# The smallest router group in native fp32, in two column tiles of TensorE

### Which function is being tuned?

```python
D_MODEL, SEQ, N_EXPERTS, N_GROUPS, EXPERTS_PER_GROUP, D_EXPERT = 1024, 256, 16, 4, 4, 512

def grouped_moe(h, router_w, router_b, w_gate, w_up, w_down):
    ...
    g_sel = jnp.argmax(grp_score, axis=-1)
    tok = jnp.arange(T)
    local = lax.top_k(biased[tok, g_sel], TOP_K)[1]
    expert = g_sel[:, None] * EXPERTS_PER_GROUP + local
    w = aff[tok[:, None], expert]
    w = w / jnp.sum(w, axis=-1, keepdims=True)
    ...
    def expert_block(args):
        xb, e = args
        hid = jax.nn.silu(xb @ w_gate[e]) * (xb @ w_up[e])
        return hid @ w_down[e]

    ys = lax.map(expert_block, (xs, blk_expert)).reshape(P, D)
    out = jnp.zeros((T, D), ys.dtype).at[tok_buf].add(ys * w_buf[:, None].astype(ys.dtype))
```

### Which lines change?

Window 4 is laid out as 64 seats, held twice (columns 0 to 63 and 64 to 127). Its gate, up and down products are plain fp32 matmuls of the unsplit weights straight from the ring slot, with 64 stationary columns and 256 moving columns each (512 each in the down products of the first three rounds); the two halves of the output columns go to partitions 0 to 63 and 64 to 127 of PSUM, two column tiles of TensorE. For these experts (every fourth) ScalarE and VectorE split neither the weights nor the gathered tokens nor the hidden features. The evictions of that window read half as many columns, there are two turns of its hidden features in place of four, and at the end of the stage its sums are returned with products over 64 partitions each.

```diff
+        small_hidden = nc.alloc_sbuf_tensor_at("small_hidden", [P, 2 * T], F32, offset=hh_addr)
...
+        def unsplit(q):
+
+            return q % 4 == 3
+
+        def unsplit_until(n):
+
+            return sum(PIECE0[s] + moe_index(which, q, half) <= n
+                       for s, (name, _, _) in enumerate(STAGES) if name == "moe"
+                       for q in range(E) if unsplit(q) for which in "gud" for half in range(2))
...
-        x4 = [bigr[:, 4096 + 1024 * i:5120 + 1024 * i].rearrange("p (k t) -> p k t", k=KT) for i in range(2)]
+        x4 = big[:, 4096:5120].rearrange("p (k t) -> p k t", k=KT)
...
             def split_in(n):
-                pe.wait_ge(split, n + 1)
+                pe.wait_ge(split, n + 1 - unsplit_until(n))
...
                             n = n0 + moe_index(which, q, half)
-                            split_in(n)
+                            if unsplit(q):
+                                piece_in(n)
+                            else:
+                                split_in(n)
...
-                                    last = three(psum[:, banks[w == 1], :], window_x(w, kt),
-                                                 both(piece, slice(0, P), i, slice(0, FE)), kt == 0, kt == KT - 1)
+                                    if w < 4:
+                                        last = three(psum[:, banks[w == 1], :], window_x(w, kt),
+                                                     both(piece, slice(0, P), i, slice(0, FE)), kt == 0, kt == KT - 1)
+                                    else:
+                                        for c in range(2):
+                                            seats = slice(HALF * c, HALF * (c + 1))
+                                            last = mm(psum[seats, banks[0], 0:256], x4[:, kt, seats],
+                                                      slot(n, GUM)[:, i, 256 * c:256 * (c + 1)], kt == 0, kt == KT - 1)
...
                 def last_down():
...
-                    for side in range(2):
-                        for f in range(4):
-                            if side == 0:
-                                split_in(n + f // 2)
-                            last = three(psum[:, YA[0] + side, :], both(h, slice(0, P), slice(f * P, (f + 1) * P)),
-                                         both(parts(n + f // 2, DN), slice(0, P), f % 2,
-                                              slice(side * 512, (side + 1) * 512)), f == 0, f == 3)
...
+                    for part in range(2):
+                        for f in range(4):
+                            if part == 0:
+                                piece_in(n + f // 2)
+                            last = small_down(h, slot(n + f // 2, DN), f, slice(256 * part, 256 * (part + 1)), YA[0] + part)
...
+                def small_down(h, piece, f, at, bank):
+
+                    c0 = f % 2 * P + f // 2 * HALF
                     for side in range(2):
+                        last = mm(psum[HALF * side:HALF * (side + 1), bank, at], h[:, c0:c0 + HALF],
+                                  piece[:, f % 2, 512 * side + at.start:512 * side + at.stop], f == 0, f == 3)
+                    return last
...
                                 f = 2 * half + i
+                                if w == 4:
+                                    last = small_down(small_hidden, slot(n, DN), f, slice(0, 512), YA[0])
+                                    continue
...
-                        for f in range(4):
+                        for f in range(4 if w < 4 else 2):
                             last = pe.transpose(psum[:, UA[w == 1], f * P:(f + 1) * P], h[:, f * P:(f + 1) * P], ident)
...
                 def high_of(m):
-                    if m < len(order_):
+                    if m < len(order_) and not unsplit(order_[m][2]):
                         high_part(n0 + m, DN if order_[m][1] == "d" else GUM)
...
                 def low_of(m):
-                    if m < len(order_):
+                    if m < len(order_) and not unsplit(order_[m][2]):
                         low_part(s, n0 + m, DN if order_[m][1] == "d" else GUM)
...
                 def hidden_low(q):
                     for w in windows_of(q):
+                        if w == 4:
+                            dve.wait_ge(moe_turned, b0 + block_of(q, w) + 1)
+                            dve.wait_ge(piece_used, n0 + moe_index("d", q - 1, 1) + 1)
+                            dve.tensor_copy(small_hidden[:, 0:FE // 2], psum[:, UA[0], 0:FE // 2]).then_inc(moe_low, 1)
+                            continue
...
-                    at = slice(512 * side, 512 * side + 512)
+                    at = slice(256 * side, 256 * side + 256)
...
-                    tt(onehot[:, t], spread(iota, 1, WINDOWS), spread(seats[:, t], 2, P), ALU.is_equal)\
+                    tt(onehot[:, t, 0:4], spread(iota, 1, 4), spread(seats[:, t, 0:4], 2, P), ALU.is_equal)\
                         .then_inc(slots_set, 1)
+                    tt(onehot[:, t, 4].rearrange("p (h j) -> p h j", h=2), spread(iota[:, 0:HALF], 1, 2),
+                       spread(spread(seats[:, t, 4], 1, HALF), 1, 2), ALU.is_equal).then_inc(slots_set, 1)
```

More of the change, by code:

```diff
@@ L67 @@
 BLOCKS = 20
+HALF = P // 2
 def bucket_table(max_distance, distances):
@@ L178, in build @@
         hT = [sb(f"hT{i}", [P, 2, T]) for i in range(2)]
+        hh_addr = -(-nc.sbuf_base // 32) * 32
         hh = [sb(f"hh{i}", [P, 2, T], F32R) for i in range(2)]
@@ L894, in gather_parts @@
                 return x23, 2, 2, (2, 3, 6, 7), 2
-            return x4, 4, 1, (4, 0), 4
+            return (x4, None), 4, 1, (4, 0), 4
         def window_x(w, kt):
-            (hi, lo), first, _, _, _ = gather_parts(0 if w < 2 else 1 if w < 4 else 2)
+            (hi, lo), first, _, _, _ = gather_parts(0 if w < 2 else 1)
             return [a[:, kt, (w - first) * P:(w - first + 1) * P] for a in (hi, lo)]
@@ L1364, in gather @@
                     pe.wait_ge(rows_low, 2 * k + 2)
-                    pe.wait_ge(slots_set, 2 * k + 2)
+                    pe.wait_ge(slots_set, 4 * k + 4)
                 for j, bank in enumerate(banks):
                     if part == 1:
-                        pe.wait_ge(gather_low, gather_count(k, 0, j))
+                        pe.wait_ge(gather_low, 8 * k + j + 1)
                     elif part == 2:
@@ L1399, in gate_up @@
                                     if q == 0:
-                                        pe.wait_ge(gather_low, gather_count(k, 0, 3))
-                                    elif q in (1, 3):
-                                        pe.wait_ge(gather_low, gather_count(k, 2, q // 2))
+                                        pe.wait_ge(gather_low, 8 * k + 4)
+                                    elif q == 1:
+                                        pe.wait_ge(gather_low, 8 * k + 8)
+                                        pe.wait_ge(gather_high, gather_count(k, 2, 0))
+                                    elif q == 3:
+                                        pe.wait_ge(gather_high, gather_count(k, 2, 1))
                                     if before(q, w) >= 0:
@@ L1418, in last_down @@
                     q, w = E - 1, WINDOWS - 1
-                    n, h = n0 + moe_index("d", q, 0), [a[0][:, :, :].rearrange("p f t -> p (f t)") for a in (hh, hl)]
+                    n, h = n0 + moe_index("d", q, 0), small_hidden
                     pe.wait_ge(moe_low, b0 + BLOCKS)
                     pe.wait_ge(moe_added, a0 + BLOCKS - 1)
-                    for side in range(2):
-                        for f in range(4):
-                            if side == 0:
-                                split_in(n + f // 2)
-                            last = three(psum[:, YA[0] + side, :], both(h, slice(0, P), slice(f * P, (f + 1) * P)),
-                                         both(parts(n + f // 2, DN), slice(0, P), f % 2,
-                                              slice(side * 512, (side + 1) * 512)), f == 0, f == 3)
[L1429 to L1432, removed]
+                    for part in range(2):
[3 more added lines that the diff above has]
+                            last = small_down(h, slot(n + f // 2, DN), f, slice(256 * part, 256 * (part + 1)), YA[0] + part)
+                            if part == 1 and f % 2:
+                                last.then_inc(piece_used, 1)
+                        if part == 0:
+                            last.then_inc(half_down, 1)
+                def small_down(h, piece, f, at, bank):
+                    c0 = f % 2 * P + f // 2 * HALF
+                    for side in range(2):
+                        last = mm(psum[HALF * side:HALF * (side + 1), bank, at], h[:, c0:c0 + HALF],
+                                  piece[:, f % 2, 512 * side + at.start:512 * side + at.stop], f == 0, f == 3)
+                    return last
                 def down(q):
@@ L1475, in give_back_last @@
                     w = WINDOWS - 1
-                    for side in range(2):
```

(40 more changed lines are left out.)

### What did one profiled run look like?

The page is one execution under the profiler, slowest core; times in us unless marked ns, Lnnn a source line. Parts: engine busy times, 40 slices in busy tenths (PEclk is TensorE's granted clock), DMA queues, the critical chain, the costliest instruction groups (busy, mean ns, idle before and its releaser), DMA issues.

```text
span 2397.7 us, 30740 instructions
## 1 busy us (share of the span) xinstructions
PE 2161.2 (90%) x12998; PEld 1889.5 (79%) x12998; DVE 1708.5 (71%) x1355; ACT 1079.3 (45%) x1128; POOL 710.4 (30%) x353
## 2 busy tenths in 40 slices
PE   6997977998999897899898869999998877999996
PEld 6896967998999896899796758777777566877775
DVE  5898436998899576799725567777773456777876
ACT  4433455334433454433334345565552334555654
POOL 2899101996899000599500000000000000000000
PEclk9998988999999897999899879999998778999998
DMA  9786614786787551778652046788774104877873
GB/s 324 264 272 210 203 54 148 265 272 229 255 263 230 168 176 62 239 258 275 182 164 82 1 158 247 279 281 302 266 253 139 36 18 158 300 256 286 314 256 131
DMA packets 281913, 495.96 MB, mean 207 GB/s; under 512 B 11816, under 2 KB 167576, under 8 KB 281616
## 3 DMA queue, kind: packets, MB, share of 16 engines
q1 hardware_dynamic: 257952, 410.20, 51.0%
q0 software_dynamic: 23552, 82.75, 10.1%
q10 hardware_dynamic: 272, 1.05, 0.1%
HBM read 486.57 MB, written 12.10 MB: 208 GB/s over the span
## 4 chain that ended last, share of the span: by engine, by line
PE 76%; DVE 12%; DMA 5%; ACT 4%; issue 3%; DVEq 0%; ACTq 0%; SPq 0%
PE psum L923 74%; DVE low L1892 3%; DMA ring<-in_moe_w_up 3%; DVE nrm L1892 2%; ACT wh L1545 2%; DMA ring<-in_ffn_w_up 2%; PE psum L983 1%; DVE hl L1892 1%; PE psum L1139 1%; DVE xl L1892 1%; DVE aux L1892 0%; DVE hh L2021 0%; DMA ring<-in_moe_w_down 0%; DVE nrm L1958 0%; DVE nrm L1966 0%
## 5 line engine op out<-in xcount | busy, mean ns | idle before, releaser
L1892 DVE TENSOR_TENSOR low<-ring,wh 128x2048 fp32r<-128x2048 f32 x386 | 1080.0, 2818 | 345.8 <-ACT wh L1545 345.3
L1545 ACT ACTIVATE wh<-ring 128x2048 fp32r<-128x2048 f32 x386 | 734.0, 1907 | 694.5 <-PE psum L923 274.9
L923 PE MATMUL psum<-xh,wh 128*128 128x256 f32 x1832 | 521.1, 284 | 11.0 <-DVE low L1892 7.4
L923 PE MATMUL psum<-xl,wh 128*128 128x256 f32 x1832 | 520.6, 284 | 0.0
L923 PE MATMUL psum<-xh,low 128*128 128x256 f32 x1832 | 518.1, 283 | 0.0
L723 POOL TENSOR_TENSOR big<-big 128x1024 f32<-128x1024 f32 x144 | 376.4, 2614 | 11.3
L923 PEld LDWEIGHTS psum<-xh,wh 128*128 128x128 f32 x1832 | 352.6, 192 | 16.4 <-issue 8.2
L923 PEld LDWEIGHTS psum<-xl,wh 128*128 128x128 f32 x1832 | 350.6, 191 | 1.5
L923 PEld LDWEIGHTS psum<-xh,low 128*128 128x128 f32 x1832 | 351.0, 192 | 0.0
L923 PE MATMUL psum<-wh,xh 128*128 128x256 f32 (+5 forms) x864 | 277.0, 321 | 12.5 <-DVEq L626 5.8
L923 PE MATMUL psum<-wh,xl 128*128 128x256 f32 (+5 forms) x864 | 275.8, 319 | 0.0
(11 more groups left out here) (326 smaller groups left out, 2491.9 us busy)
## 6 DMA issues: line engine op xcount, KB each, us to landing
ring<-in_moe_w_gate SPq DMA_DIRECT2D x64, 1024.0 KB, 5.2
ring<-in_moe_w_up SPq DMA_DIRECT2D x64, 1024.0 KB, 5.3
ring<-in_moe_w_down SPq DMA_DIRECT2D x64, 1024.0 KB, 5.0
big<-in_ada_w POOLq DMA_DIRECT2D x48, 1024.0 KB, 8.1
ring<-in_ffn_w_gate SPq DMA_DIRECT2D x44, 1024.0 KB, 5.4
ring<-in_ffn_w_up SPq DMA_DIRECT2D x44, 1024.0 KB, 5.7
ring<-in_ffn_w_down SPq DMA_DIRECT2D x44, 1024.0 KB, 6.0
ring<-in_mlstm_w_in SPq DMA_DIRECT2D x16, 1024.0 KB, 5.6
```

Of the source, the lines that this page charges most:

```text
L923: return pe.matmul(out_, lhsT, rhs, start=start, stop=stop, **kw)
L1545: act.activation(wh[n % PARTS][:, 0:w], ring[n % RING][:, 0:w], ACT.Copy).then_inc(high, 1)
L1892: return dve.tensor_tensor(out_, a, b, op)
```

### What were the times without the change?

| | before |
|---|---|
| median of 3 runs | 2402.5 us (2398.89 to 2406.62) |
| the profiled execution's own time | 2399.52 us |
| its span in the profile | 2397.7 us |
| PE busy | 2161.2 us (90%) |
| DVE busy | 1708.5 us (71%) |
| ACT busy | 1079.3 us (45%) |
| DMA | 495.96 MB, mean 207 GB/s |
| chain that ended last | PE 76%, DVE 12%, DMA 5%, ACT 4%, issue 3% |

### What was predicted before the run?

The prediction took TensorE to set the pace in the expert stages; 3.7 us a round, 30 us over eight rounds, plus some 3.5 us at each of two stage ends, gave 37 us less: 2365 us, between 2342 and 2390.

### What happened to the run time?

The edit saved 0.59% of the run time.

The changed kernel takes 2387.03 us (median of 5 runs, 2381.17 to 2391.78), the kernel before 2400.45 us beside it (5 runs, 2397.52 to 2406.62). The ratio is 0.9941, with a 95% interval of 0.9923 to 0.9959: faster by 13.4 us, where 37 us were forecast. The profiled execution took 2391.78 us, its span 2390.0 us.

What follows compares the result with a forecast made beforehand.

Steps and rivals of the forecast that it cites:

- TensorE sets the pace of the round: In the router's expert stages, TensorE is busy for 86.14 us of a four-group round of 88.70 us, DMA engines for 0.79.
- A K step falls from 0.71 to 0.46 us: Smallest group: two native fp32 products of 0.23 us, one after the other, replace three matmuls per K step, 0.25 us less.
- The forecast's rival: Column tiles overlap, a step costs 0.23 us, the next transfer binds, about 1 us more per round: 2357 us, chance a quarter.
- The wait of 1.6 us before the small group's up products goes: Before the smallest group's up products, TensorE's 1.6 us wait for split weight pieces goes, since nothing is split there.
- New waits take back 3.9 us a round: TensorE waits 2.9 us for the next down pieces and loses 1.0 us at the next group's up products.
- the 2.9 us of the estimate: Before the next down products, TensorE waits about 2.9 us for their pieces, as gate and up are shorter.
- that 1.0 us: At the next group's up products, 1.0 us of the down products' gain is lost to waiting.
- At each stage's end 3.5 us go: At each stage's end a low part of 2.20 us goes and the halves shrink: some 3.5 us, twice.
- the 3.7 us of the last round: Net gain put on every round, the last included: 4.0 + 1.6 + 2.0 - 2.9 - 1.0 = 3.7 us.
- the sum of a middle round: Gate and up 4.0, wait 1.6, down 2.0, less new waits of 2.9 and 1.0: 3.7 us gained a round.

### Why the change gained a third of what was forecast

The forecast was 2365 us, 37 us below the time before; the change took 2387.03 us, 13.4 us below it. The direction held, but only through the last round of each stage; in the middle rounds, where a gain was forecast too, time was lost.

**The main cause.** Natively in fp32 the smallest group needs less of TensorE, but it falls into a stretch in which the DMA engines were nearly full already: the 1 MB weight pieces of the three smaller groups follow each other there through a ring of five slots (in the kernel before, the DMA share was 0.94 there, at 341 GB/s). The saved time came back as waits for split pieces, with a DMA share of 1.00 and 1.03 in them, and after the waits TensorE's clock was at 0.65 and 0.50. With half the bytes of every expert piece the change was worth 40.5 us (2378.04 to 2337.51 us) in place of 13.4 us. With all bytes, but unused filler products on TensorE in the two waits of a round, the changed kernel took 2374.44 us, 12.6 us less than without them, at a clock of 1.00 behind the waits: that is what the whole clock gives back, net of the fillers. With fillers that give TensorE back about the time that the change saves in the first three rounds of a stage, and the slots released at the old pace, it took 2371.29 us, 15.7 us less than the change; this run holds the clock up too, and what its pace adds to that is not shown. As the changed kernel stands, TensorE's saved time in those rounds did not merely earn nothing, it cost.

**Point by point.**

- *TensorE sets the pace of the round.* This held before (86.14 of 88.70 us busy), but it was the reading that misled: the round is a mean of parts with different loads. In the part of the smaller groups TensorE and the DMA engines were both near their limits; the DMA share of 0.79 over the whole round hid that. With half the bytes the kernel before took 85.7 us a round with TensorE busy throughout.
- *A K step falls from 0.71 to 0.46 us.* The size was right by luck, through two errors that cancel. The forecast took 16 records in 3.64 us for 16 products of 0.23 us, and the two column tiles as one after the other. A native fp32 product leaves two records, so those were 8 products of 0.455 us; and the changed kernel's 16 gate products, two for a step, took 3.63 us, so the two tiles work at the same time: 3.63/8 = 0.454 us a step. The Trainium skill, "TensorEngine Tiling (Array Packing)", Key Properties, says that different tiles can run matmuls in parallel; this trace agrees with it, since pairs take as long as one product. The forecast's rival, that the tiles overlap and a step costs 0.23 us, had the overlap right and the price wrong, from the same misread row.
- *The wait of 1.6 us before the small group's up products goes.* It did: that wait is in none of the rounds after.
- *New waits take back 3.9 us a round.* Too small. The wait before the third group's down products, right behind the small group's gate and up products, was 2.2 to 3.9 us in the first three rounds of a stage, near the 2.9 us of the estimate, but the one before the second group's up products grew from about 1 to about 4 us (3.97 to 4.48), 3 us more where 1.0 us was put. The work of TensorE beside the transfer became 0.9 us shorter, which is that 1.0 us; the other 2 us come from the transfer ahead of the wait, which the forecast reckoned with 5.40 us and which took up to 7.75 us (5.28 us in the same round before). The slots now come free in bursts: this piece was issued 1.9 us after the one ahead of it, 2.8 us before the change, while a piece of 1.05 MB at 373 GB/s, the rate during the wait, takes 2.8 us by estimate.
- *What was not in the sum: the clock.* In the profiled execution of the changed kernel the 24 matmuls behind the wait before the third group's down products took 8.59, 8.12 and 8.43 us in three of the rounds, where the pace before gives 5.67 us, and the 72 behind the wait before the second group's up products 18.5 to 19.2 us in place of 16.9. Added up these are about 19 us in the two stages (8 us at the first place, 11 us at the second); filler products in the waits got 12.6 us back. The Trainium skill, "TensorE: Matmul & The Clock Gate", HAM oscillation, describes a kernel whose every tile starts at the low clock again because compute is shorter than the DMA wait between tiles. The trace agrees that the clock can be low after such a wait, 0.65 and 0.50 after those of 3.25 and 4.48 us; but here some 40 us of TensorE's work lie between two of them, far more than a wait.
- *At each stage's end 3.5 us go beside the 3.7 us of the last round.* About right: the end of a stage fell by 9.6 and 8.4 us, against 7.2 us. This is all of the gain. Most of it is TensorE's busy time, which fell by 7.8 and 6.6 us (24 K steps at 0.71 less 0.454 us are 6.1 us by estimate); TensorE's waits there, those for VectorE's low parts of the last outputs among them, fell by 1.8 us each. Neither part was tried alone.

So the step that failed is the sum of a middle round: 3.7 us less was forecast, and 0.9 to 4.3 us more was measured in the four full ones. Two terms of it failed. The new waits were sized with the transfer's old time, which is about 2 us a round too little at the second group's up products. The clock was put at nothing: with half the bytes TensorE was busy for 80.05 and 80.06 us in such a round, with all of them for 82.23 and 84.23 us at the same number of matmuls, and these 2.2 to 4.2 us are matmuls at the lower clock. The bytes are the root of both; with half of them the clock was 1.00 in these rounds.

### What carries over to other kernels?

Before an engine is made faster, read its neighbours' load in the very stretch where the time would be saved, not over the stage: with a DMA share of 0.94 there the saved time turned into waits here. If the faster engine is TensorE, price each new wait twice, since the matmuls after it may run at the lower clock; cheap filler products in an unavoidable wait can win back time (12.6 us here, next to 13.4 us for the change itself). Count records against the products in the code before taking a duration per product.

### What did the runs show of the hardware?

- Two native fp32 products of 64 stationary columns in two column tiles take as long as one: 16 in 3.63 us, against 8 in 3.64 us of a product with 30 stationary columns in one tile, both at a granted clock of 1.00.
- A native fp32 product of 256 moving columns takes 0.455 us, and leaves two records in the trace. The fp32r matmul of 512 columns takes 0.236 us.
- TensorE's clock fell in the waits that the change made, or within 1 us behind one (0.50 from 1.0 us after the end of a wait of 4.03 us): the 24 down products behind the wait of 3.25 us ran at 0.65 and took 2.8 us longer, the first 4.1 us behind the wait of 4.48 us ran at 0.50. It did not fall at each of them: behind the wait of 2.64 us the first record of the down products is 0.50 us, as with fillers, where it is 0.80 us behind that of 3.25 us.
- The granted clock did not fall with half-width products: with fillers in the waits it was 1.00 throughout the stretch, at a DMA share of 1.05 and 394 GB/s.
